# Splitting each 2 MB weight load into four transfers of 32 partitions

**Profiler page.** How to read it: one execution, slowest core, us unless ns; L and a number is a source line. 1 busy time by engine, 2 the same in 40 slices (tenths; PEclk the granted TensorE clock), 3 DMA queues, 4 the chain that set the end, 5 groups by cost and what they waited for, 6 DMA issues and landing times.

```text
span 465.6 us, 5978 instructions; the slowest of 8 cores (462.8 to 465.6 us)
## 1 busy us (share of the span) xinstructions
PE 368.5 (79%) x2346; PEld 185.2 (40%) x2346; DVE 62.1 (13%) x199; ACT 68.5 (15%) x187; POOL 15.1 (3%) x26
## 2 busy tenths in 40 slices
PE   0998989999996789988867787666867698666685
PEld 0932325899992343323222222222222432223344
DVE  0300101110158930000000100000000310000000
ACT  1200001200185351111110010000200121010200
POOL 1000000000024400000000000000000000000000
PEclk9999999999997899998998798999998799989999
DMA  7999999999999999999999999999999999999995
GB/s 220 324 342 342 341 345 338 346 341 348 341 345 340 348 336 335 350 343 336 352 342 343 342 350 343 338 350 343 349 346 345 341 343 345 345 334 343 341 330 188
DMA packets 13251, 156.13 MB, mean 335 GB/s; under 512 B 1516, under 2 KB 2668, under 8 KB 3880
## 3 DMA queue, kind: packets, MB, share of 16 engines
q1 hardware_dynamic: 12528, 154.65, 96.8%
q10 hardware_dynamic: 696, 1.11, 0.7%
HBM read 154.85 MB, written 0.91 MB: 334 GB/s over the span
## 4 chain that ended last, share of the span: by engine, by line
DMA 98%; issue 1%; PE 0%; SPq 0%; ACT 0%; DVE 0%; ACTq 0%; DVEq 0%
DMA w_sb<-stream 98%; PE psum L923 0%; SPq L407 0%; SPq L416 0%; ACT w_sb L652 0%; ACT x_room_sb L647 0%; PE psum L934 0%; ACT rms_sb L594 0%; DVE r_sb L1141 0%; SPq L430 0%; DVEq L1140 0%; ACTq L651 0%; ACTq L593 0%; ACTq L646 0%
## 5 line engine op out<-in xcount | busy, mean ns | idle before, releaser
L763 PE MATMUL psum<-w_sb,norm_room_sb 128*64 128x512 f32 (+2 forms) x640 | 143.6, 595 | 39.3 <-DMA w_sb<-stream 33.8
L763 PEld LDWEIGHTS psum<-w_sb,norm_room_sb 128*64 128x64 f32 x640 | 49.3, 146 | 124.6 <-issue 119.8
L763 PE MATMUL psum<-w_sb,hidden_room_sb 128*64 128x512 f32 x176 | 44.5, 645 | 17.8 <-DMA w_sb<-stream 17.7
L708 PE MATMUL psum<-w_sb,norm_room_sb 128*32 128x512 f32 (+1 forms) x576 | 53.5, 522 | 4.3 <-DMA w_sb<-stream 4.2
L735 PE MATMUL psum<-hidden_room_sb,w_sb 128*128 128x96 f32 x352 | 39.7, 275 | 0.0
L735 PEld LDWEIGHTS psum<-hidden_room_sb,w_sb 128*128 128x128 f32 x352 | 39.5, 192 | 0.4 <-issue 0.4
L708 PEld LDWEIGHTS psum<-w_sb,norm_room_sb 128*32 128x32 f32 x576 | 19.8, 110 | 36.6 <-issue 33.5
L763 PEld LDWEIGHTS psum<-w_sb,hidden_room_sb 128*64 128x64 f32 x176 | 14.1, 146 | 45.5 <-issue 45.5
L923 PE MATMUL psum<-w_sb,hidden_room_sb 128*64 128x128 f32 (+2 forms) x182 | 22.6, 378 | 6.5 <-DMA w_sb<-stream 6.5
L1158 DVE SCALAR_TENSOR_TENSOR w_sb<-psum,r_sb,norm_room_sb 128x512 f32<-128x512 f32 (+1 forms) x9 | 6.4, 707 | 156.0 <-PE psum L763 100.5
L683 PE MATMUL psum<-x_room_sb,w_sb 128*128 128x96 f32 x96 | 13.1, 300 | 11.3 <-DVE x_room_sb L983 11.3
(11 more groups left out here) (111 smaller groups left out, 141.6 us busy)
## 6 DMA issues: line engine op xcount, KB each, us to landing
w_sb<-stream SPq DMA_DIRECT2D x70, 2048.0 KB, 12.2
w_sb<-stream SPq DMA_DIRECT2D x3, 1024.0 KB, 9.1
w_sb<-stream SPq DMA_DIRECT2D x2, 768.0 KB, 8.6
w_sb<-stream SPq DMA_DIRECT2D x2, 512.0 KB, 8.8
w_sb<-stream SPq DMA_DIRECT2D x2, 384.0 KB, 8.7
w_sb<-stream SPq DMA_DIRECT2D x4, 128.0 KB, 7.5
x_gains_sb<-x_gains ACTq DMA_DIRECT2D x1, 404.0 KB, 9.7
w_sb<-stream SPq DMA_DIRECT2D x1, 256.0 KB, 7.4
```

The source lines that it names most:

```text
L708: mm = pe.matmul(psum[s * GROUP:(s + 1) * GROUP, EARLY_BANK[t] + g, 0:2 * width], xn[:, k, g * GROUP:(g + 1) * GROUP], weights(c, at + 2 * ...
L763: mm = pe.matmul(psum[half_rows(h), b, 0:rhs[h].shape[-1]], lhs[h], rhs[h], start=start, stop=stop)
```

**Timings so far.**

| | before |
|---|---|
| time, median of 3 (lowest to highest) | 467.46 us (467.03 to 467.69) |
| profiled execution: its time | 467.49 us |
| profiled execution: span of the slowest core (all cores) | 465.6 us (462.8 to 465.6) |
| granted TensorE clock, by core | 0.927 to 0.956 |
| TensorE matmuls busy | 368.5 us, 79% |
| VectorE, ScalarE, GpSimd busy | 62.1, 68.5, 15.1 us |
| load queue, share of 16 DMA engines | 96.8%, 154.65 MB |
| mean rate over the span | 335 GB/s |

**Computes.**

```python
D_MODEL, D_FF = 1024, 2816
def swiglu(h, w_in, w_out):
    gate, up = jnp.split(h @ w_in, 2, axis=-1)
    return (jax.nn.silu(gate) * up) @ w_out

for l in range(DEPTH):
    x = x + 0.5 * swiglu(rmsnorm(x, norm_g[l, 0]), ffn_w_in[l, 0], ffn_w_out[l, 0])
    h = rmsnorm(x, norm_g[l, 1])
    m = conv_heads_mixer(h, ...) if l % 2 == 0 else pool_mixer(h, ...)
    x = x + m
    x = x + 0.5 * swiglu(rmsnorm(x, norm_g[l, 2]), ffn_w_in[l, 1], ffn_w_out[l, 1])
y = rmsnorm(x, final_norm_g)
```

**Modification.** Each 2 MB load becomes four transfers, one for each 32 partitions ("bands"), with the same columns. There is one semaphore per band. Band b of a load is issued when band b of the load just ahead has landed on all engines, so that three to four bands, 1.5 to 2 MB, are under way in place of one to two loads. TensorE waits for all four bands. The pieces of the last three units stay whole; a piece is issued when all has landed up to 3/4 of a unit ahead of it, in place of a whole unit.

```diff
--- before.py
+++ after.py
@@ -56,7 +56,7 @@
 PAIR = 2 * KD * P
 DOWN = KF * P
 UNIT, RING = 2 * PAIR, 9
-LANDINGS = 12
+BANDS, BAND = 4, P // 4
 SPARE = 2
 EARLY_CHUNKS = KF + 2 * KD
 
@@ -186,7 +186,7 @@
 TAIL_AT = [TAIL_BEGIN + sum(TAIL_PIECES[:n]) for n in range(len(TAIL_PIECES) + 1)]
 STORES_AFTER = len(TAIL_PIECES) - 6
 assert TAIL_AT[-1] == END and {*LOAD_AT[TAIL:]} <= {*TAIL_AT}
-FLIGHT = 2
+AHEAD = 3 * UNIT // 4
 GAP = P
 Y_COLS = (slice(0, 3 * HALF // 8), slice(3 * HALF // 8, HALF))
 
@@ -332,7 +332,7 @@
         def half_cols(h):
             return slice(h * HALF // 2, (h + 1) * HALF // 2)
 
-        w_landed = [sem(f"w_landed{i}") for i in range(LANDINGS)]
+        w_landed = [sem(f"w_landed{b}") for b in range(BANDS)]
         x_landed, par_landed, rows_landed = sem("x_landed"), sem("par_landed"), sem("rows_landed")
         hist_c_landed = sem("hist_c_landed")
         history_placed = sem("history_placed")
@@ -412,24 +412,26 @@
                 if i != SPARE_LOAD and unit + n > RING:
                     sp.wait_ge(w_used, used_for(unit + n - 1 - RING))
 
-            def landed(i):
-                sp.wait_ge(w_landed[i % LANDINGS], 16 * (i // LANDINGS + 1))
+            def landed(i, b):
+                sp.wait_ge(w_landed[b], 16 * (i + 1))
 
             for i in range(TAIL):
                 room(i)
-                if i >= FLIGHT:
-                    landed(i - FLIGHT)
-                fetch(LOAD_AT[i], LOAD_AT[i + 1]).then_inc(w_landed[i % LANDINGS], 16)
+                at, lo, hi = place(LOAD_AT[i]), LOAD_AT[i], LOAD_AT[i + 1]
+                for b in range(BANDS):
+                    rows = slice(b * BAND, (b + 1) * BAND)
+                    if i > 0:
+                        landed(i - 1, b)
+                    sp.dma_start(w[rows, at:at + hi - lo], a["stream"][rows, lo:hi]).then_inc(w_landed[b], 16)
             for part in range(len(TAIL_AT) - 1):
                 lo = TAIL_AT[part]
                 if lo in LOAD_AT:
                     room(load_of(lo))
-                ahead = lo - (FLIGHT - 1) * UNIT
-                pieces = sum(end <= ahead for end in TAIL_AT[1:])
+                pieces = sum(end <= lo - AHEAD for end in TAIL_AT[1:])
                 if pieces:
                     sp.wait_ge(tail_landed[pieces - 1], 16)
                 else:
-                    landed(load_of(ahead) - 1)
+                    landed(TAIL - 1, min(BANDS, (lo - AHEAD - LOAD_AT[TAIL - 1]) * BANDS // UNIT) - 1)
                 fetch(lo, TAIL_AT[part + 1]).then_inc(tail_landed[part], 16)
             sp.wait_ge(tail_landed[STORES_AFTER], 16)
             sp.wait_ge(pair_done, A_PAIRS + KA)
@@ -660,7 +662,8 @@
 
                 for i in loads_begun_by(c):
                     if i < TAIL:
-                        pe.wait_ge(w_landed[i % LANDINGS], 16 * (i // LANDINGS + 1))
+                        for b in range(BANDS):
+                            pe.wait_ge(w_landed[b], 16 * (i + 1))
 
             def tile(c, t):
                 return weights(c, t * P, (t + 1) * P)
```

**Outcome.** Change in run time: +52.7%.

| | before | after |
|---|---|---|
| time, median (lowest to highest), 6 runs each | 467.54 us (467.03 to 468.46) | 714.45 us (711.07 to 716.44) |
| ratio, with its 95% interval | | 1.5271 (1.5251 to 1.5292) |
| span of the slowest core (all cores) | 465.6 us (462.8 to 465.6) | 712.6 us (706.7 to 712.6) |
| granted TensorE clock, by core | 0.927 to 0.956 | 0.783 to 0.824 |
| mean rate over the span | 335 GB/s | 219 GB/s |

What follows compares the result with a forecast made beforehand. The prediction took the stream of weights to bound the kernel and summed 467.5 us before, 2.3 us for completions and 1 us for the first load to 471 us, range 464 to 720.

Steps and rivals of the forecast that it cites:

- The stream of weights bounds the kernel.: Load queue: every one of 71 waits ends on a landing, 406.2 us in all; DMA engines busy at 337 to 345 GB/s.
- The likeliest case, 471 us.: Whole kernel: 467.5 us before, plus 2.3 us for completions and 1 us for the first load; chance of slower 0.70.
- The price of that rival.: All sixteen engines write to the same 32 partitions: rate falls by up to half, near 690 us at 1.5 times; chance 0.4.
- 4.6 us of work stays queued when a quarter lands: enough: Load queue, less in flight: enough for a new issue unless engines drift over 2 us apart.
- Completions and transfers, 2.3 us.: DMA engines: three more completions per load on each, taken as 0.5%, 2.3 us; upper bound 4%, 18 us.
- The first load, 1 us.: Start of the stream: the first load is only 1 MB and the second now waits for its quarter, costing 1 us.
- The three waits of TensorE and 1.3 us of issuing are off the path.: TensorE waits for loads, never the reverse; issuing takes 1.3 us in a period of 6.1 us, so neither bounds.
- The other side, 463 us, by holding the engines close together.: Weight stream: engines kept within a load of each other lift it by 1%, for 463 us; chance of faster 0.17.

**Why the prediction missed.**

The main cause: with transfers of 32 neighbouring partitions the sixteen DMA engines of a core write into the same part of SBUF at once, and together they moved 219 GB/s there in place of 345. Giving the same transfers every fourth partition in place of 32 neighbours, one line of code, with the same gate, took the kernel from 714.45 us to 487.67 us, and a 16 KB packet from 1.20 to 0.79 us in the mean. By the ratios to the kernel before, 1.5271 and 1.0351, that is 230 us of the 247 us lost. With the partitions near and the memory rows apart it stayed at 717.01 us; with the partitions apart and the rows near it took 486.94 us. So it is the SBUF side and not the memory. As many transfers with as many bytes under way, but a quarter of the columns for all 128 partitions, took 493.86 us, so the number of transfers is not the main cause.

- **"The stream of weights bounds the kernel."** Right, and the reason that the whole loss shows: the chain of waits is 96% loads after, and 148 MB in bands at 219 GB/s are 675 us of the 712.6. (The 337 to 345 GB/s that it gives from 5 us on begin at 20 us; from 5 to 10 us it was 262, from 10 to 20 us 326. Nothing hung on this.)
- **The likeliest case, 471 us.** This is the step that failed. The sum had terms for completions (2.3 us) and for the first load (1 us), and put at nothing what a transfer's partitions do to the rate. The prediction knew of this as a rival, that all engines write to the same 32 partitions at once, priced it at 690 us and gave it 0.4. Measured: 714.45 us, with 219 GB/s where the sum kept 345. No row of the kernel before has a transfer over part of the partitions at size, so a rate of 345 GB/s for such transfers was as unproven as any other; the prediction took it over from whole loads as if it belonged to the queue.
- **The price of that rival.** It was "up to half" of the rate, set at 1.5 times. The stretches show 219 against 345 GB/s, 1.58 times, over the part of the stream that is in bands. The Trainium skill, "SBUF — State Buffer", Door 1, gives 27.2 GB/s for a port and 8 ports for partitions 0..31; its estimate, 8 x 27.2 = 218 GB/s, agrees with the 219 GB/s of the trace. Laid beside the 345 GB/s of the kernel before, that estimate would have given 1.58 times.
- **"4.6 us of work stays queued when a quarter lands: enough."** Enough that no engine stood idle, but not free of cost, which was hidden under the main loss. Bands of every fourth partition took 1.0351 times the kernel before with 1.5 to 2 MB under way, and 1.0048 times with 3.5 to 4 MB: 14 us for the shallow gate. The prediction looked for such a cost in engines that drift over 2 us apart and run out of work. They did neither: by the times at which the sixteen engines signal a band's landing, the first and the last of them finished it 1.1 to 1.3 us apart (3.0 to 4.4 us with the deep gate), the DMA share stayed at 0.99 to 1.00, and a packet took 0.79 us in the mean in place of 0.76. That packets take longer because the engines are held close together fits this, but is not shown by itself.
- **"Completions and transfers, 2.3 us."** Right in size: with every fourth partition in place of neighbours and two loads ahead, four times as many transfers cost 0.48% (0.35 to 0.61), 2.2 us.
- **"The first load, 1 us."** About right: in the first 10 us the cores moved 0.30 MB less than before in the mean, which is 0.9 us at 345 GB/s, though the slower bands are part of that.
- **"The three waits of TensorE and 1.3 us of issuing are off the path."** Right: the same waits and issues stand in the kernel with bands of every fourth partition and two loads ahead, which took 469.77 us beside 467.70.
- **The other side, 463 us, by holding the engines close together.** Nothing of this came, and the runs point the other way. With every fourth partition, the gate that held the engines close cost 14 us. With neighbouring bands and the same band of the load two ahead as the gate, so that engines may drift, one core's engines went from 1.8 us to about 9 us apart, its rate climbed from 212 to 313 GB/s and its span fell to 635.1 us, while the gate of the change kept all cores at 218 to 226 GB/s from 200 to 400 us and at spans of 706.7 to 712.6 us. The kernel's time hardly gained by that, 710.51 us in one run, since its slowest core stayed near 219 GB/s.

**What to carry to other kernels.**

Before a transfer is split, ask which partitions each piece reaches, not only how many bytes it has: let every transfer that must be fast span all 128 partitions, or at least be spread over them (every fourth, not 32 neighbours). A gate that waits for all engines should leave more than one load queued: here 1.5 to 2 MB cost 3% against 3.5 to 4 MB at the same transfers. Count a busy share of 99% as "something is under way", and read the rate and the time of one packet beside it.

**What the runs showed of the hardware.**

- Transfers of 32 neighbouring partitions moved 219 GB/s, and those of 64 neighbours began at 212 to 219 GB/s; 32 partitions at a step of four moved 326 to 335 GB/s with the same gate from 200 to 400 us, and 342 to 344 GB/s with two loads ahead. Neighbours are what costs, not the number of partitions.
- The loss is shared in time and not fixed to a transfer. The same 32-partition transfers ran at 212 and at 313 GB/s on one core of one run, while the first and the last engine to finish a band went from 1.8 to about 9 us apart; and issuing the bands as 0, 2, 1, 3 alone took 670.11 us in place of 714.45 us. Distance alone doesn't decide it: another core of the first of these runs had engines 14 us apart at 218 GB/s.
- The Trainium skill, "SBUF — State Buffer", 'Can I just issue two DMAs to hit both halves?', has two transfers to the two halves together only 6% faster than one. The stream of bands starts near such a rate here (211 to 217 GB/s from 20 to 40 us), but that is not its limit: with two loads under way, bands reached 313 GB/s, 1.43 times 219, late in a run.
- The TensorE clock followed the stream: 0.927 to 0.956 of full speed at 335 GB/s, 0.783 to 0.824 at 219 GB/s, where TensorE stood waiting more. The time did not hang on it.
